# Turning the normed retention rows on VectorE and through memory, and the cached forget logs in the layout

## What was changed

The normed rows are turned by two transposes of VectorE, in squares of 32x32, in its block 6 of the keys. GpSimd stores the squares to memory at block 7, in four stores of 128 KB (pieces of 128 bytes) and one of the sample's columns (pieces of 16 bytes), so that the matrix lies turned there, and loads it back as a whole at block 9. GpSimd also zeroes the 32 sample rows ahead of the norm, as all 32 are turned. The cached forget logs are laid out turned on the host and loaded straight to their place in `cum`. The products with the identity for both, and the copies from their banks, go. The waits follow.

```diff
-G_ROOT, G_RET, G_KEYS, G_LF, G_PT, G_FO, G_PS, G_PF, G_SO = (0, 1, 5, 16, 20, 44, 46, 47, 48)
+G_ROOT, G_RET, G_KEYS, G_LF, G_PT, G_FO, G_PS, G_PF, G_SO = (0, 1, 5, 13, 16, 40, 42, 43, 44)
-YN_AFTER = 8
-YN_GROUPS = 3
+YN_AT, YN_STORE, YN_LOAD = 6, 7, 9
...
+    ynTd = nc.dram_tensor("ret_normed_T", (D, MINE), F32, kind="Internal").ap()
+    ynq = place(98, "ret_normed_squares_T", [P, D // SQUARE, SQUARE])
+    ynqs = place(102, "ret_normed_squares_T_sample", [SQUARE, D // SQUARE, SQUARE])
...
 # sync: constants
-                             (crow[:], clf), (g2T[:], norm2_gT), (gnT[:], ret_gn_gT), (gqT[:], q_norm_gT)):
+                             (g2T[:], norm2_gT), (gnT[:], ret_gn_gT), (gqT[:], q_norm_gT)):
...
 # gpsimd, in the loop over the 18 blocks of keys
+                if i == 1:
+                    pool.wait_ge(kT_ok, 1)
+                    nc.gpsimd.memset(yns[0:SQUARE, :], 0.0).then_inc(yz_ok, 1)
...
-                if i == YN_AFTER + YN_GROUPS - 1:
-
-                    wait_turn(pool, g_yn(2))
+                if i == YN_STORE:
+                    pool.wait_ge(yn_ok, 1)
+                    by_square = ynTd.rearrange("(f c) t -> c f t", c=SQUARE)
+                    for g in range(P // SQUARE):
+                        c0 = OWN_S + SQUARE * g
+                        pool.dma_start(by_square[:, :, c0:c0 + SQUARE], ynq[SQUARE * g:SQUARE * g + SQUARE, :, :]).then_inc(yn_out, 16)
+                    pool.dma_start(by_square[:, :, 0:OWN_S], ynqs[:, :, 0:OWN_S]).then_inc(yn_out, 16)
+                if i == YN_LOAD:
+                    pool.wait_ge(yn_out, 16 * (P // SQUARE + 1))
+                    pool.dma_start(ynT[:], ynTd.rearrange("(k p) t -> p k t", p=P)).then_inc(yn_in, 16)
+                    pool.dma_start(cum[:, TOK:TOK + NPAST], cache_logfT).then_inc(lfc_in, 16)
                     pool.dma_start(ahead[:], c_ahead).then_inc(lfc_in, 16)
                     pool.dma_start(present[:], c_present).then_inc(lfc_in, 16)
...
 # tensor, after a block of keys
-                x = i - YN_AFTER
-                if 0 <= x < YN_GROUPS:
-
-                    pe.wait_ge(y_read, 1)
-                    g = g_yn(x)
-                    turn_free(g)
-                    if x < 2:
-                        for e in range(4):
-                            c = (4 * x + e) * P
-                            mm = nc.tensor.transpose(turn(g)[:, e * P:e * P + P], yn[:, c:c + P], ident[:])
-                    else:
-                        for k in range(KC):
-                            mm = nc.tensor.transpose(turn(g)[:, k * OWN_S:k * OWN_S + OWN_S], yns[0:OWN_S, k * P:k * P + P],
-                                                     ident[0:OWN_S, 0:OWN_S])
-                    mm.then_inc(turn_done, 1)
...
-                else:
-                    for e in range(NPAST // P):
-                        mm = nc.tensor.transpose(turn(G_LF + x)[0:FH, e * P:e * P + P], crow[:, e, :], ident[:])
...
 # scalar
-                x = i - YN_AFTER
-                if 0 <= x < YN_GROUPS:
-                    g = g_yn(x)
-                    wait_turn(act, g)
...
 # vector
+                dve.wait_ge(yz_ok, 1)
...
+                if i == YN_AT:
+                    dve.wait_ge(y_read, 1)
+                    nc.vector.transpose(ynq[:].rearrange("p f t -> p (f t)"), yn[:])
+                    nc.vector.transpose(ynqs[:].rearrange("p f t -> p (f t)"), yns[0:SQUARE, :]).then_inc(yn_ok, 1)
...
-            dve.wait_ge(lfc_in, 32)
+            dve.wait_ge(lfc_in, 48)
...
-            wait_turn(dve, G_LF + 3)
-            nc.vector.tensor_copy(cum[:, TOK:TOK + NPAST], turn(G_LF + 3)[0:FH, :]).then_inc(turn_read[(G_LF + 3) % 2], 1)
...
-            for g in (g_yn(1), g_yn(2)):
-                wait_turn_read(dve, g)
+            dve.wait_ge(yn_in, 16)
```

More of the change, by code:

```diff
@@ L73 @@
 G_ROOT, G_RET, G_KEYS, G_LF, G_PT, G_FO, G_PS, G_PF, G_SO = (
-    0, 1, 5, 16, 20, 44, 46, 47, 48)
-G_END = 49
-YN_AFTER = 8
-YN_GROUPS = 3
+    0, 1, 5, 13, 16, 40, 42, 43, 44)
+G_END = 45
+YN_AT, YN_STORE, YN_LOAD = 6, 7, 9
 def n_fk(i):
@@ L93, in g_st @@
     return G_KEYS + 2 * h + 2 - (h + 1 == RH)
-def g_yn(x):
-    return G_KEYS + 2 * RH + x
 DENSE, TURN, SC, OUT = 0, 2, 4, 7
@@ L169, in block_cols, with layer @@
     return c, c + block_rows(b)
-def layer(nc, x_tok, x_few, x_own, x_mine_T, x_first, x_rest, state_ret, cache_kT, cache_v, cache_logf, norm1_gT, b_forget, q_norm_gT, k_norm_g,
+def layer(nc, x_tok, x_few, x_own, x_mine_T, x_first, x_rest, state_ret, cache_kT, cache_v, cache_logfT, norm1_gT, b_forget, q_norm_gT, k_norm_g,
           ret_gn_gT, norm2_gT, w_strips, w_fv, w_own,
@@ L187, in layer @@
     cv = cache_v.rearrange("l b (c p) h d -> p (l b c) (h d)", p=P)
-    clf = cache_logf.rearrange("l b (c p) h -> p (l b c) h", p=P)
     pst = o_pst.rearrange("h d v -> d h v")
@@ L244, in layer @@
     lfr = sb("logf_rows", [P, NB, FH])
-    crow = sb("cache_logf_rows", [P, NPAST // P, FH])
     mx = sb("neg_max", [P, FH + 1])
@@ L402, in layer @@
     y_read = sem("ret_out_normed")
+    yz_ok = sem("ret_normed_sample_zeroed")
+    yn_ok = sem("ret_normed_squares_turned")
+    yn_out = sem("ret_normed_stored")
+    yn_in = sem("ret_normed_T_landed")
     st_out = sem("states_stored")
@@ L634, in _ @@
             sp.wait_ge(kv_out, 16 * 6)
-        CONSTS = 16 * 9
+        CONSTS = 16 * 8
         @block.gpsimd
@@ L912, in turn_gates @@
                 turn_free(G_LF + x)
[L913 to L916, removed]
-                else:
-                    for e in range(NPAST // P):
-                        mm = nc.tensor.transpose(turn(G_LF + x)[0:FH, e * P:e * P + P], crow[:, e, :], ident[:])
+                for e, b in enumerate(LF_GROUPS[x]):
+                    m = block_rows(b)
+                    mm = nc.tensor.transpose(turn(G_LF + x)[0:FH, e * P:e * P + m], lfr[0:m, b, :], ident[0:m, 0:m])
                 mm.then_inc(turn_done, 1)
@@ L931, in _ @@
                         turn_gates(2)
-                        turn_gates(3)
                     strip_block(N_FV + NB * s + b, u, b, FV_W)
@@ L1652, in _ @@
                 if b == 4:
+                    dve.wait_ge(yn_out, 16 * (P // SQUARE + 1))
                     for i in (len(FOX_ROWS) - 2, len(FOX_ROWS) - 1):
@@ L1686, in _ @@
                 nc.vector.tensor_tensor(lfT[:, c0:c1], turn(g)[0:FH, 0:c1 - c0], present[:, c0:c1], ALU.mult).then_inc(turn_read[g % 2], 1)
-            wait_turn(dve, G_LF + 3)
-            nc.vector.tensor_copy(cum[:, TOK:TOK + NPAST], turn(G_LF + 3)[0:FH, :]).then_inc(turn_read[(G_LF + 3) % 2], 1)
-            for x in (2, 3):
+            for x in (1, 2):
                 wait_turn_read(dve, G_LF + x)
@@ L1912, in place_tables @@
             "c_mask_s": mask_s.reshape(P, SKEY)}
-SHARED = ["state_ret", "cache_kT", "cache_fox_v", "cache_fox_logf", "norm1_gT", "b_forget", "q_norm_gT", "k_norm_g",
+SHARED = ["state_ret", "cache_kT", "cache_fox_v", "cache_logfT", "norm1_gT", "b_forget", "q_norm_gT", "k_norm_g",
           "ret_gn_gT", "norm2_gT", "w_strips", "w_fv", "w_own"]
@@ L1941 @@
     plain += [by_rows(a["w_ff2"][0][512 * g:512 * g + 512, 512 * half:512 * half + 512], 4) for half in range(2) for g in range(8)]
-    lay = {"w_strips": np.stack(strips), "w_fv": np.stack(fv), "w_own": np.stack(plain), "cache_kT": a["cache_fox_k"][0, 0].transpose(1, 2, 0), "q_norm_gT": a["q_norm_g"].reshape(P, 1),
+    lay = {"w_strips": np.stack(strips), "w_fv": np.stack(fv), "w_own": np.stack(plain), "cache_kT": a["cache_fox_k"][0, 0].transpose(1, 2, 0), "cache_logfT": a["cache_fox_logf"][0, 0].T, "q_norm_gT": a["q_norm_g"].reshape(P, 1),
            **{n + "T": a[n].reshape(KC, P).T for n in ("norm1_g", "ret_gn_g", "norm2_g")}}
```

## What the kernel has to compute

```python
# retention_out
yc = y - jnp.mean(y, axis=-1, keepdims=True)
yn = yc * lax.rsqrt(jnp.mean(yc * yc, axis=-1, keepdims=True) + EPS)
yn = yn.reshape(b, t, RET_V_W) * gn_g
return silu(rg) * yn                  # then @ w_ret_out
# sample_layer
c = jnp.cumsum(jnp.concatenate([cache_logf, logf], axis=1), axis=1)   # (512 + 32) x 8 heads
# fox_attend
s = s + cq[..., :, None] - ck[..., None, :]
```

## The kernel as it stood

| | |
|---|---|
| time, median of 3 runs | 640.46 us (639.65 to 641.33) |
| the profiled execution's own time | 640.73 us |
| span of its slowest core (core 3) | 638.9 us |
| spans of the 8 cores | 634.4 to 638.9 us |
| TensorE matmul busy | 623.6 us (98%) |
| VectorE busy | 284.5 us (45%) |
| ScalarE busy | 180.8 us (28%) |
| GpSimd busy | 86.6 us (14%) |
| chain that ended last | TensorE 84%, DMA 9%, VectorE 4%, ScalarE 2% |
| granted TensorE clock, mean of each core | 0.994 to 0.997 |

### Profiler output for the unedited kernel

One profiled execution on the slowest core, in us unless ns is written; L12 is line 12 of the kernel. 1 busy time (PEld: TensorE's weight loads), 2 busy tenths in 40 slices (PEclk: granted clock), 3 DMA queues, 4 the chain that ended last, 5 costly groups with the idle time before them and its releaser, 6 DMA issues.

```text
span 638.9 us, 10176 instructions; the slowest of 8 cores (634.4 to 638.9 us)
## 1 busy us (share of the span) xinstructions
PE 623.6 (98%) x4162; PEld 564.7 (88%) x4162; DVE 284.5 (45%) x705; ACT 180.8 (28%) x495; POOL 86.6 (14%) x153
## 2 busy tenths in 40 slices
PE   7979999999999999999999999999999999999997
PEld 6868778788667778899999999989899999999997
DVE  4697975635568656632115018645302333330000
ACT  5595532233321332212211155434220011110000
POOL 0111111000334444500001111103000000000000
PEclk9999999999999999999999999999999999999999
DMA  7984616433112422321007797998998999999200
GB/s 219 282 254 115 203 50 189 160 137 132 33 34 91 137 62 48 89 78 52 38 36 232 201 284 212 262 277 254 304 349 304 337 349 340 341 345 322 109 18 18
DMA packets 26990, 116.56 MB, mean 182 GB/s; under 512 B 5624, under 2 KB 7160, under 8 KB 17856
## 3 DMA queue, kind: packets, MB, share of 16 engines
q1 hardware_dynamic: 17136, 86.04, 41.0%
q0 software_dynamic: 9664, 29.87, 17.1%
q10 hardware_dynamic: 144, 0.00, 0.0%
HBM read 108.41 MB, written 7.48 MB: 181 GB/s over the span
## 4 chain that ended last, share of the span: by engine, by line
PE 84%; DMA 9%; DVE 4%; ACT 2%; issue 1%; POOL 0%; SPq 0%; DVEq 0%; POOLq 0%
PE banks L943 20%; PE banks L754 15%; PE banks L755 15%; PE banks L756 15%; PE banks L1092 9%; DMA cache_v_rows<-cache_fox_v 4%; DMA fkT_head<-fox_keys_T 2%; PE banks L780 2%; PE banks L781 2%; PE banks L980 2%; DMA x_first_T<-x_first 1%; DMA o_k<-normed_rows 1%; DVE normed_rows L1628 1%; ACT row_squares L1220 1%; PE banks L968 1%
## 5 line engine op out<-in xcount | busy, mean ns | idle before, releaser
L754 PE MATMUL banks<-w_hi,x_first_lo 128*128 128x512 f32 (+1 forms) x192 | 69.8, 363 | 2.9 <-DVE x_first_lo L1486 2.4
L755 PE MATMUL banks<-w_lo,x_first_hi 128*128 128x512 f32 (+1 forms) x192 | 68.7, 358 | 0.0
L756 PE MATMUL banks<-w_hi,x_first_hi 128*128 128x512 f32 (+1 forms) x192 | 68.6, 357 | 0.0
L754 PE MATMUL banks<-w_hi,x_rest_lo 128*128 128x512 f32 (+1 forms) x144 | 52.3, 363 | 3.2 <-issue 3.2
L694 POOL DMA_DIRECT2D fox_keys_T<-fkT_stage x68 | 43.8, 651 | 85.3 <-DVE fkT_stage L1603 84.1
L755 PE MATMUL banks<-w_lo,x_rest_hi 128*128 128x512 f32 (+1 forms) x144 | 52.2, 363 | 0.0
L756 PE MATMUL banks<-w_hi,x_rest_hi 128*128 128x512 f32 (+1 forms) x144 | 52.0, 361 | 0.0
L546 DVE TENSOR_TENSOR w_lo<-w_raw,w_hi 128x2048 fp32r<-128x2048 f32 (+2 forms) x24 | 37.2, 1576 | 28.4 <-ACT w_hi L541 28.4
L754 PEld LDWEIGHTS banks<-w_hi,x_first_lo 128*128 128x128 f32 x192 | 36.1, 188 | 8.5 <-DVE x_first_lo L1486 3.0
L756 PEld LDWEIGHTS banks<-w_hi,x_first_hi 128*128 128x128 f32 x192 | 36.1, 188 | 4.2
L755 PEld LDWEIGHTS banks<-w_lo,x_first_hi 128*128 128x128 f32 x192 | 36.2, 188 | 3.9
(11 more groups left out here) (324 smaller groups left out, 1246.5 us busy)
## 6 DMA issues: line engine op xcount, KB each, us to landing
w_raw<-w_own SPq DMA_DIRECT2D x21, 1024.0 KB, 17.1
w_plain<-w_own SPq DMA_DIRECT2D x21, 1024.0 KB, 17.9
w_extra<-w_own SPq DMA_DIRECT2D x18, 1024.0 KB, 16.3
w_raw<-w_strips SPq DMA_DIRECT2D x10, 1024.0 KB, 8.5
fkT_head<-fox_keys_T POOLq DMA_DIRECT2D x8, 536.0 KB, 5.8
neg_cumsum_bc<-neg_cumsum POOLq DMA_DIRECT2D x8, 536.0 KB, 10.2
fox_keys_T<-fkT_stage POOLq DMA_DIRECT2D x66, 64.0 KB, 2.3
w_raw<-w_fv SPq DMA_DIRECT2D x6, 688.0 KB, 6.6
```

The costliest lines, as they stand in the source:

```text
L754: nc.tensor.matmul(out, a_lo, b_hi, start=first, stop=False)
L755: nc.tensor.matmul(out, a_hi, b_lo, start=False, stop=False)
L756: return nc.tensor.matmul(out, a_hi, b_hi, start=False, stop=last)
```

## A guess before measuring

TensorE was taken to bound the stage of the change. From 640.46 us, a 2.5 us later block start less 0.4 us for the cache products gave 642.56, say 642.5 us, range 640.6 to 645.3 us.

## Measured

New time over old: 1.0224, so slower.

The change made the kernel slower: 654.93 us (653.38 to 657.19, 4 runs) against 640.55 us before, a ratio of 1.0224 with a 95% interval of 1.0207 to 1.0241, so 14.4 us. The profiled execution took 653.38 us, its slowest core 651.6 us.

A forecast was written before the change was run, and what follows sets the result against it.

The forecast's parts named there:

- VectorE's two new transposes delay the block of keys right behind them: After VectorE's transpose at 204.10 us: 2.7 us of new transposes in 1.19 us idle, so TensorE's block at 208.69 us starts 1.5 us later.
- The store of normed keys that VectorE waits for is issued 1.5 us later: Store issued at 218.74 us, right after its rows: claimed to move by the same 1.5 us as the key rows.
- GpSimd's five issues: GpSimd, before the awaited store: five new stores of some 0.9 us each, about 4.5 us more to issue, an estimate.
- The half megabyte of small pieces ahead of it: Before TensorE's block at 227.47 us: small pieces share queue and engines with the weight loads, about 1 us more.
- the 2.5 us of the prediction: TensorE's block at 227.47 us: claimed to start 1.5 + 1.0 = 2.5 us later, waiting for rows behind the awaited store.
- The wait has no cost beyond its length: TensorE's block at 227.47 us: its wait was counted only as a 2.5 us later start, with no clock term.
- The four removed products of the cached logs gain 0.4 us: TensorE behind the block at 227.47 us: only the cache products gain, 0.4 us, since TensorE waits little later on.
- What the removed products of the normed rows gave is swallowed in the wait: TensorE before the block at 227.47 us: whatever the removed products gave there vanishes in the wait for the store.
- The prediction's way to a kernel that isn't slower: Store lands in some 5 us instead of 7.5, second wait vanishes, 1.5 us delay meets 2.1 us gain: 639.9 us.

## Afterwards

### Why the direction was right and the size wrong

The main cause of the 14.4 us is the layout of the new matrix in memory. Its pieces of 128 bytes start 16 bytes past a multiple of 32 in every second row. With a row of 640 instead of 528 bytes and the same pieces at multiples of 128 bytes, in the same order and with the same waits, the kernel took 642.97 us, 1.0019 times the time before, against 1.0224 with the change. The same row of 640 bytes with the pieces shifted by 16 bytes took 663.68 us, 1.0327 times. With the layout of the change, but without its 16-byte pieces, it took 650.92 us, and with its five stores issued only after the store that VectorE waits for, 645.81 us. Pieces that start there keep the DMA engines as busy at far less throughput: from 220 to 222 us they moved 113 GB/s at a share of 0.89, against 285 GB/s at 0.95 before and 327 GB/s at 1.05 with the aligned pieces. Everything that is under way is late: the weight loads landed in 20.8 us instead of 8.2, and the store of normed key rows in 20.5 us instead of 7.5. VectorE has to wait for that store before it writes the next key rows, and TensorE for those rows. TensorE sat idle for 15.05 us where it had been 0.41 us. The forecast of a slower kernel came true by a wait that it had placed rightly and sized wrongly.

The Trainium skill, in "Collectives: The Full Stack", section "Rules for kernel authors", advises buffers aligned to 32 bytes, because it prevents read-modify-write by the hardware. It says so of the buffers of collectives; the runs agree for plain stores from SBUF, with 642.97 us for the layout in which all pieces start at multiples of 128 and 663.68 us for the one in which none starts at a multiple of 32. Whether 32 is the boundary, and that the engines really read and modify, is not shown by any run here.

Point by point:

- **VectorE's two new transposes delay the block of keys right behind them (block 8) by 1.5 us.** Right in kind. They took 1.20 and 1.19 us, 2.4 instead of 2.7 us, and TensorE's wait in front of that block grew from 0.27 to 1.55 us, by 1.3 us.
- **The store of normed keys that VectorE waits for is issued 1.5 us later.** About right: against the stage, which ran 1.0 us earlier in the trace after, it was 0.9 us later; by the clock it wasn't later at all (218.65 and 218.74 us). GpSimd's five issues took 3.9 us (4.5 were estimated) and fitted in the gap it had.
- **The half megabyte of small pieces ahead of it, sharing the queue and the engines with the weight loads, costs about 1 us of landing.** This is the step that failed. The term had no row behind it, and the step never asked where in memory the pieces start. From issue to landing the awaited store took 13 us more (20.5 instead of 7.5), and the block of keys that depends on it (block 11) began at 240.4 us instead of 227.5, 13 us later, not the 2.5 us of the prediction. Even with aligned pieces the store took 2 us more (9.6).
- **The wait has no cost beyond its length.** Such a cost wasn't thought of: during the 15 us without work the granted clock fell from 1.00 to 0.50 (the lower of its two levels, 1.2 GHz), and the first 12 products behind it started some 0.43 us apart instead of 0.23. That is 12 x 0.2 = 2.4 us more. The Trainium skill, in "TensorE: Matmul & The Clock Gate", section "Wait — 56ns, not 53.3ns?", gives 426.7 ns between the starts of products with 512 columns at the low clock, and the trace has 0.43 us.
- **The four removed products of the cached logs gain 0.4 us.** With only the cached logs laid out turned, and the rows left to TensorE as before, the kernel was 2.8 us faster (ratio 0.995, 0.9932 to 0.9968). With an untouched spare tile in the place of the removed one besides, which keeps the old addresses, it was 0.8 us faster (0.9991, 0.9973 to 1.0009); that agrees with 0.4 us, and also with no gain at all. The rest, some 2 us, is that tiles behind the removed one begin 128 bytes lower, and products on them start 0.227 us apart instead of 0.232.
- **What the removed products of the normed rows gave is swallowed in the wait.** Right: TensorE was busy for 2.4 us less, and as block 11 waits for the store, not for TensorE, that only made the wait longer.

The terms can be put together for the slowest core, from the first products of the retention scores to those of the forget logs. The wait at block 11 adds 14.6 us, that at block 8 adds 1.3 us and the low clock 2.4 us. The products of the rows take off 1.5 us (0.60, 0.60 and 0.65 us, less their overlaps) and the shifted addresses 2.3 us (that stretch took 173.6 instead of 175.9 us with only the cached logs turned). The sum is 14.5 us; the trace has 190.7 instead of 175.9 us, 14.8 more. Outside this stretch the execution after was 2.1 us shorter, 0.4 us of it by the estimate for the products of the cache; the rest is not explained, and executions of one kernel differ by as much. The prediction's way to a kernel that isn't slower, in which the store lands in 5 us and the wait vanishes, had the right place and the wrong sign.

What is left of the rows' way through memory with an aligned layout is still a loss. It is 0.7% slower (1.0019) than with only the cached logs turned (0.995). On its slowest core the two transposes, in a gap of VectorE that holds only 1.2 us, and an awaited store that lands in 9.6 instead of 7.5 us leave TensorE idle for 4.12 us at block 11, and behind it the clock is at 0.50 again for some 12 products, another 2.4 us. Whether it would gain with the transposes at a later block wasn't tried.

### What to carry to other kernels

When a matrix goes through memory in small pieces, look at the byte where each piece starts, and pad the pitch and the first column so that all start on a boundary (multiples of 128 bytes is what was tried here); a measured landing time is safe only for pieces with the same starts. A store that some engine waits for is exposed to all traffic issued around it, in its own queue and in others: look for the waits on stores before adding any. A wait of some microseconds on TensorE can also cost clock behind it. And when a small tile is taken out, compare the distance of unrelated instructions before and after, as the addresses behind it move.

### What the runs showed of the hardware that was not expected

- Stores of 128-byte pieces from SBUF to memory, four of 128 KB at the same point of the kernel: their median time to land was 14.2 us on the slowest core (10.3 to 14.3 over the eight) with every second row's pieces 16 bytes past a multiple of 32, and 6.2 us (4.6 to 6.2) at multiples of 128 bytes.
- While such stores run, loads of another queue slow down as well: those of 688 KB landed in 20.8 instead of 8.2 us, and in 9.7 us beside the aligned stores.
- After 4.12 us of waiting TensorE was granted 0.50 of its clock, as after 15.05 us, for the first 12 products each time.
- Products of 128x512 in rounded float32 start 0.232 us apart when the tiles of their stationary side are placed from byte 91264 of the partition on, and 0.227 us from byte 91136 on. By this estimate of the addresses the first is 128 past a multiple of 256 and the second a multiple of 256. With 344 columns it is 0.158 and 0.157 us. Why, and whether the loading of the weights or the reading of the columns is slower, stays open.
